# Fifteen projection chunks instead of nine between the index scores, with two gate tiles moved forward in the projection

## The diff under test

The order of the projected tiles is altered: two of the eight tiles of the gate `ga` come right behind the four `f` tiles, ahead of `rq`, `ak`, `av` and `aq`. The number of chunks among the scores goes from 9 to 15, so that one chunk follows every seventh unit and the tiles f1, f2, f3, ga0 and ga1 are done there. As the spilled tiles are then no longer contiguous, their count goes by a list; the wait for the query scale moves to the first `aq` tile, and the decay's activations on ScalarE are placed two tile numbers later, which is again behind the second tile after the scores.

```diff
-PROJECTED = ([("iq", j) for j in range(4)] + [("ik", 0)] + [("f", j) for j in range(4)] + [("rq", j) for j in range(4)]
-             + [("ak", 0), ("av", 0)] + [("aq", j) for j in range(4)] + [("ga", j) for j in range(8)]
+PROJECTED = ([("iq", j) for j in range(4)] + [("ik", 0)] + [("f", j) for j in range(4)] + [("ga", j) for j in range(2)]
+             + [("rq", j) for j in range(4)] + [("ak", 0), ("av", 0)] + [("aq", j) for j in range(4)] + [("ga", j) for j in range(2, 8)]
              + [("gb", j) for j in range(8)] + [("bg", j) for j in range(4)] + [("bi", j) for j in range(4)])
...
-    EARLY = 9
+    EARLY = 15
     gap = len(units) // EARLY
     early = {gap * (j + 1) - 1: (NI + 1 + j // 3, j % 3) for j in range(EARLY)}
...
-    FIRST_SPILL = PROJECTED.index(("aq", 0))
+    SPILLED = [n for n, (kind, j) in enumerate(PROJECTED) if kind in SP]
...
-                m = n - FIRST_SPILL
+                m = SPILLED.index(n)
...
                     if m == 0:
                         act.wait_ge(ki_out, 48)
+                    if kind == "aq" and j == 0:
                         act.wait_ge(qs_set, 8)
...
-            if n == NI + 5:
+            if n == NI + 7:
                 dc.decay(act, s_mm, len(units))
```

## What the kernel has to compute

```python
aq, ak, av, iq, ik, iw, bq, bf, bi, bg, ga, gb = jnp.split(h @ w_in, offs, axis=-1)
# index scores of a block of 128 queries, 8 heads of 64
logits = jnp.einsum('bqhd,bsd->bqhs', qi, ki) * (IDX_DIM ** -0.5)
score = jnp.einsum('bqhs,bqh->bqs', jax.nn.relu(logits), wi)
score = jnp.where((kc[None, :] <= qc[:, None])[None], score, -jnp.inf)
_, idx = lax.top_k(score, topk)                    # 256 keys of each query
# gates and decay
logf = jnp.log(lbh + (1.0 - lbh) * jax.nn.sigmoid(fx))        # fx = bf
mixed = (jax.nn.sigmoid(ga) * (oa @ wa) + jax.nn.sigmoid(gb) * (ob @ wb)) @ wo
```

## The kernel as it stood

| | before |
|---|---|
| median of 3 runs | 2667.78 us (2665.2 to 2668.51) |
| profiled execution, its own time | 2667.49 us |
| its span in the profile | 2665.8 us |
| TensorE matmuls busy | 2546.8 us (96%) |
| VectorE busy | 1540.0 us (58%) |
| ScalarE busy | 973.0 us (36%) |
| GpSimd busy | 747.9 us (28%) |
| stretch 870 to 966 us (index scores): TensorE, VectorE, ScalarE busy | 88.84, 62.17, 55.23 us |
| stretch 1010 to 1100 us (bisection, projection): TensorE, VectorE busy | 90.00, 84.62 us |

### One profiled run, no edit

How to read it: one execution, slowest core, us unless ns; L and a number is a source line. 1 busy time by engine, 2 the same in 40 slices (tenths; PEclk the granted TensorE clock), 3 DMA queues, 4 the chain that set the end, 5 groups by cost and what they waited for, 6 DMA issues and landing times. The chain is left out here.

```text
span 2665.8 us, 51584 instructions
## 1 busy us (share of the span) xinstructions
PE 2546.8 (96%) x18852; PEld 2486.7 (93%) x18852; DVE 1540.0 (58%) x3482; ACT 973.0 (36%) x1947; POOL 747.9 (28%) x526
## 2 busy tenths in 40 slices
PE   7999999999999999999989988999999999999996
PEld 7999999999989799999987877999899999999996
DVE  5444444444464689999636574555754444444447
ACT  4333333333353552222524574212633333333332
POOL 2433333333311112122211220312143333333333
PEclk8999999999999999999999899999999999999998
DMA  3111111111222012222230000622011111111112
GB/s 114 46 51 47 47 47 47 47 47 47 66 66 57 21 32 57 94 93 90 89 99 1 9 1 9 194 67 81 1 49 48 47 47 47 48 53 56 47 48 81
DMA packets 150364, 149.35 MB, mean 56 GB/s; under 512 B 20784, under 2 KB 137104, under 8 KB 150240
## 3 DMA queue, kind: packets, MB, share of 16 engines
q1 hardware_dynamic: 146784, 134.48, 16.5%
q10 hardware_dynamic: 3456, 13.17, 1.2%
HBM read 123.82 MB, written 23.79 MB: 55 GB/s over the span
## 5 line engine op out<-in xcount | busy, mean ns | idle before, releaser
L611 PE MATMUL ffn_ps<-ffn_xh,ffn_wh 128*128 128x268 f32 x2240 | 640.0, 286 | 0.0
L612 PE MATMUL ffn_ps<-ffn_xl,ffn_wh 128*128 128x268 f32 x2240 | 639.8, 286 | 0.0
L613 PE MATMUL ffn_ps<-ffn_xh,ffn_wl 128*128 128x268 f32 x2240 | 639.8, 286 | 0.0
L459 POOL TENSOR_TENSOR ffn_wl<-ffn_raw,ffn_wh 128x512 fp32r<-128x512 f32 x240 | 304.2, 1288 | 510.4 <-ACT ffn_wh L455 510.4
L611 PEld LDWEIGHTS ffn_ps<-ffn_xh,ffn_wh 128*128 128x128 f32 x2240 | 422.0, 188 | 0.0
L612 PEld LDWEIGHTS ffn_ps<-ffn_xl,ffn_wh 128*128 128x128 f32 x2240 | 421.4, 188 | 0.0
L613 PEld LDWEIGHTS ffn_ps<-ffn_xh,ffn_wl 128*128 128x128 f32 x2240 | 421.2, 188 | 0.0
L72 PE MATMUL ffn_ps<-ffn_hid_hi,ffn_wh 128*128 128x268 f32 x1408 | 404.5, 287 | 0.4 <-DVE y L727 0.4
L73 PE MATMUL ffn_ps<-ffn_hid_lo,ffn_wh 128*128 128x268 f32 x1408 | 403.6, 287 | 0.0
L74 PE MATMUL ffn_ps<-ffn_hid_hi,ffn_wl 128*128 128x268 f32 x1408 | 401.7, 285 | 0.0
L72 PE MATMUL ixp_ps<-h_hi,ixp_hi 128*128 128x384 f32 (+1 forms) x1032 | 339.0, 328 | 10.1 <-POOL ixp_lo L1211 3.9
(11 more groups left out here) (339 smaller groups left out, 4590.9 us busy)
## 6 DMA issues: line engine op xcount, KB each, us to landing
ffn_raw<-in_ffn_wu SPq DMA_DIRECT2D x22, 1024.0 KB, 5.4
ffn_raw_dn<-in_ffn_wd SPq DMA_DIRECT2D x22, 1024.0 KB, 4.9
ffn_raw<-in_ffn_wg SPq DMA_DIRECT2D x20, 1024.0 KB, 5.3
ixp_raw<-in_w_in SPq DMA_DIRECT2D x39, 512.0 KB, 3.8
spill<-y ACTq DMA_DIRECT2D x24, 536.0 KB, 2.7
mo_sig<-spill SPq DMA_DIRECT2D x64, 134.0 KB, 3.2
y_spill<-y SPq DMA_DIRECT2D x4, 1072.0 KB, 5.5
y<-y_spill SPq DMA_DIRECT2D x4, 1072.0 KB, 8.8
```

Source lines behind the costliest of these rows:

```text
L459: pool.tensor_tensor(self.operand(self.w_lo, idx, idx >= 14), self.source(idx), self.operand(self.w_hi, idx, idx >= 14).bitcast(F32), ALU. ...
L611: pe.matmul(out, hi[:, k, :], x_hi[:, k, :], start=k == 0 and o in (0, 1, 2), stop=False, skip_group_check=True)
L612: pe.matmul(out, hi[:, k, :], x_lo[:, k, :], start=False, stop=False, skip_group_check=True)
L613: mm = pe.matmul(out, lo[:, k, :], x_hi[:, k, :], start=False, stop=k == 3, skip_group_check=True)
```

## Forecast, written ahead of the run

VectorE's chain from the last score was taken to set when the tail begins. The terms +9 - 3 + 1 = +7 us gave a forecast of 2675 us, range 2665 to 2685 us.

## Timing with the edit

The kernel now needs 0.97% more time.

| | before | changed |
|---|---|---|
| median of 9 runs | 2667.78 us | 2695.03 us (2688.57 to 2709.33) |
| ratio to the kernel before | | 1.0097, 95% interval 1.0078 to 1.0116 |
| span of the profiled execution | 2665.8 us | 2696.6 us |

The change makes the kernel about 27 us slower. The head of the changed kernel's page: TensorE's busy time grew by 3 us only; VectorE's and ScalarE's are as before.

The account below looks back on a forecast made before the run.

Parts of the forecast that it names:

- The direction: Whole kernel: slower, by +7 us; slower by over 0.2% was given a chance of 0.54.
- the mechanism: Behind the scores: VectorE's chain from the last score sets the tail; TensorE arriving some 14 us sooner only stands longer.
- the price of six chunks at full clock: Score stage: six moved chunks take 23.4 us of TensorE, from 11.71 us a tile.
- the 3 us given back: VectorE's chain behind the scores: two tiles' weight splits fewer beside it, at 1 to 2 us each, -3 us.
- The 1 us allowed for the longer stand: Tail: a longer standstill of TensorE before VectorE's scans costs +1 us.
- the waits that the chunks would fill: Score stage: TensorE's relu waits, 14.8 us and 6.5 us, partly overlapping; added chunks fill about 14.5 us.
- The term: End of the score stage: the last score comes about 9 us later, +9 us.
- the case on the other side: Score stage: chunks fill all 21.3 us, last score 2 us later, VectorE gains 6 us, about 2663 us; no separate chance.

## Afterwards

### Why the prediction was wrong

**The cause of the outcome.** Six more projection chunks among the index scores delay the last score by 31.9 us, and VectorE's chain from the last score (bisection, mask, decay scans) sets when the tail of the projection, its last seven tiles, can go on. Less the 4.0 us that this chain gained, the tail starts 28.0 us later, and the kernel takes 2695.0 us in place of 2667.8 us. TensorE's gain behind the scores became a longer stand before the tail: 19.68 us in place of 2.84 us. That is shown from both ends. With three rounds of the bisection taken out of the changed kernel, VectorE's chain shorter and nothing else altered, it took 2676.1 us in place of 2695.0 us. With the same taken out of the kernel before, it took 2661.1 us in place of 2668.8 us, for there TensorE's own work came next. With the new order of the tiles but nine chunks, the time was that of the kernel before (ratio 0.9985, interval 0.9953 to 1.0017).

**What was right.** The direction, and the mechanism: VectorE counted from the last score sets the tail, and TensorE's earlier arrival is lost in a stand. Also the price of six chunks at full clock, 23.4 us, and the 3 us given back because two weight splits fewer on GpSimd fall beside VectorE's chain: 25 fell there instead of 27, and from the last score to the exponentials the chain took 327.6 us instead of 331.6 us, 4.0 us less. The 1 us allowed for the longer stand did not show: the last projection matmul was 27.8 us later and the tail's start 28.0 us later.

**The step that failed: the waits that the chunks would fill.** The prediction took the waits of TensorE for the relu, 14.8 us in weight loads and 6.5 us in matmuls, and let the new chunks fill 14.5 us of them, so that the last score would be 9 us late. In the sum they filled nothing. The stretches of score units between the chunks took 56.1 us in all before and 57.2 us after, and 56.3 us with only six chunks. The term measured +31.9 us, not +9 us, for three reasons:

- Here the waits of the weight loads were mostly not idle time of TensorE. In four stretches of the kernel before no matmul waited for a relu, though the weight loads waited 3.8 us there in all. Without a wait of the matmuls a unit took 0.42 us in the stretches of twelve units before and 0.39 us in the stretches of seven after, so by that estimate shorter stretches could save some 4 to 5 us in 112 units, not 14.5 us. The matmuls' own waits for the relu, which grew from 6.5 us to 11.9 us, took that back.
- The waits that were idle time hang on the tiles, not on the number of units between chunks. Before, 4.9 of the 6.5 us lay in the two stretches in which GpSimd split the weights of the next tile. Each tile among the scores brings such a split and ScalarE's part of it. The changed kernel had three such stretches (5.4 to 6.1 us where seven units otherwise took 2.4 to 2.9 us), and three more of 4.05 to 4.42 us, where ScalarE had other work between the relus: its own part of a weight split (1.06 us) in two, and a table load for the gate's sigmoid (1.28 us) in one. With the split of three tiles cut to a sliver in the changed kernel, all stretches took 51.0 us in place of 57.2 us, and the kernel 2687.5 us. The Trainium skill ("SBUF — State Buffer", section "Who interferes with whom") states that a VectorE instruction with two inputs in SBUF contends with a GpSimd instruction that reads SBUF. The trace agrees: six accumulations of 328 columns took 4.78 us beside a split and 2.92 us without it.
- Behind some of the waits TensorE's clock was lower for the chunk that followed. Behind a stand of 1.57 us the granted clock was 0.50 (1.2 GHz), and the chunk took 5.1 us instead of 4.2 us. Four chunks of the changed kernel ran so for a part, 4.2 us in all. The clock fell before as well (0.50 behind a stand of 1.75 us), but there the score units that followed in the longer stretch took it. In the profiled execution of the kernel before no chunk ran so; in two other executions with nine chunks one and two chunks took 4.9 to 5.2 us, so this part varies by a few us.

The remaining 3.2 us lie at the end of the scores. A wait of GpSimd for the last score stayed at the same tile number, so that it now held back the split of the very first tile behind the scores, and two splits fell on VectorE's last seven accumulations, which took 8.69 us. But with that wait two tiles later the kernel still took 2694.5 us (ratio 1.0109, interval 1.0043 to 1.0176): the splits then fell among the scores and cost as much there. It is a part of the sum and not the cause.

**The range.** It ended at 2685 us. The sum let the waits be filled to two thirds, and the case on the other side fully; that none were filled was in neither. The bound for that stood in the same rows: 23.4 us for six chunks, which would have put the upper end at about 2690 us. What the added tiles bring along (splits, clock) was in no term. Only in part settled is how the loss among the scores divides between splits and clock, as each slower chunk follows a split. At one place two traces part them: with GpSimd's wait two tiles later, the same stand of 1.86 us left the granted clock at 1.00, and stretch and chunk took 5.18 us and 4.18 us, where at 0.50 they took 5.43 us and 5.30 us. There 1.4 us hung on the clock, and the split with ScalarE's part of it cost some 2.5 us without it. Why the clock fell behind the one stand and not behind the other is open.

### What to carry to other kernels

Before work is moved into a stage's waits, see whether those waits are idle time of the engine that is to do it: add up the stretches between the pieces already there, with more and with fewer of them. Here the sum stayed at 56 to 57 us with six, nine and fifteen chunks, so each chunk cost at least its full length. And find out which engine's chain starts at the end of the stage: work that is put ahead of that start costs that chain, whatever the mover gains behind it.

### What the runs showed of the hardware

A short stand of TensorE can cost more than its length: after one of 1.57 us the granted clock was 0.50, and matmuls of 384 columns came every 0.32 us instead of 0.17 to 0.18 us for about 2 us more. The Trainium skill ("TensorE: Matmul & The Clock Gate", "Part 1: The HAM clock gate") says that the gate follows how busy TensorE has lately been; the trace agrees, with 0.50 behind that stand and 0.99 in the same chunk from 947.5 us on. Not every stand did it: with GpSimd's wait two tiles later the granted clock was 1.00 behind a stand of 1.86 us. Behind the stand of 19.68 us, too, the granted clock was 0.50 at first; two time windows of the changed kernel:

```profile
1330.20:1333.20 3.00, 2.99 (x9) 3.00 (x10) 0.00 (x0) 2.52 (x4) 0.84 (x1) 0.50 0.45 183
1333.20:1370.00 36.80, 36.80 (x227) 36.80 (x227) 15.79 (x28) 24.29 (x45) 8.76 (x4) 1.00 0.24 74
```

The seven times longer stand did not cost more than the one of 2.84 us before: the last projection matmul kept its distance to the start of the tail within 0.2 us.
